# Expert places dealt out over the partitions by a permuted slot constant

**Profile.** The page is one execution under the profiler, slowest core; times in us unless marked ns, Lnnn a source line. Parts: engine busy times, 40 slices in busy tenths (PEclk is TensorE's granted clock), DMA queues, the critical chain, the costliest instruction groups (busy, mean ns, idle before and its releaser), DMA issues.

```text
span 348.2 us, 9551 instructions
## 1 busy us (share of the span) xinstructions
PE 301.8 (87%) x4283; PEld 245.3 (70%) x4283; DVE 88.6 (25%) x242; ACT 68.7 (20%) x153; POOL 44.0 (13%) x61
## 2 busy tenths in 40 slices
PE   0499992379999999999999999999999999987380
PEld 0288992269999999999999999999854445432120
DVE  0231656940020202020202020202021101101695
ACT  1254551001121212121212121211121101110141
POOL 4000010221020202020202020202022111110033
PEclk9999985559999999999999999999999999999785
DMA  7999999998999999999999999999999999983905
GB/s 235 401 420 423 421 419 423 354 280 303 328 393 351 418 360 417 377 411 372 415 369 408 361 401 337 418 372 418 370 413 368 377 381 421 415 338 150 409 8 241
DMA packets 21709, 126.16 MB, mean 362 GB/s; under 512 B 3135, under 2 KB 4175, under 8 KB 8864
## 3 DMA queue, kind: packets, MB, share of 16 engines
q1 hardware_dynamic: 17040, 111.94, 82.1%
q0 software_dynamic: 3904, 10.94, 9.2%
q10 hardware_dynamic: 720, 2.62, 2.2%
HBM read 118.42 MB, written 9.70 MB: 368 GB/s over the span
## 4 chain that ended last, share of the span: by engine, by line
PE 80%; DMA 11%; DVE 5%; ACT 1%; issue 1%; SPq 0%; POOL 0%; POOLq 0%; DVEq 0%; ACTq 0%
PE bank L1055 29%; PE bank L1052 18%; PE bank L1046 16%; DMA ring<-in_pool_w 4%; PE bank L1032 4%; PE bank L946 4%; PE bank L979 3%; DMA ring<-expert_parts 2%; DMA gx<-normed_rows,slots 2%; DMA expert_parts<-yrow,half_slots 2%; PE bank L1040 2%; PE bank L961 2%; PE bank L962 1%; ACT gx L485 1%; DVE h L912 1%; DVE h L904 1%
## 5 line engine op out<-in xcount | busy, mean ns | idle before, releaser
L1055 PE MATMUL bank<-ring,x_in 128*32 128x128 f32 x960 | 110.6, 276 | 0.0
L1052 PE MATMUL bank<-ring,x_in 128*32 128x384 f32 x960 | 109.3, 494 | 0.0
L1055 PEld LDWEIGHTS bank<-ring,x_in 128*32 128x32 f32 x960 | 104.3, 111 | 0.4
L817 DVE COPY yrow<-bank 32x128 f32<-32x128 f32 (+2 forms) x46 | 18.5, 402 | 142.3 <-PE bank L1055 103.0
L1055 PE MATMUL bank<-ring,act_in 128*32 128x128 f32 x480 | 54.0, 273 | 0.0
L1052 PE MATMUL bank<-ring,act_in 128*32 128x384 f32 x480 | 53.4, 486 | 0.0
L1055 PEld LDWEIGHTS bank<-ring,act_in 128*32 128x32 f32 x480 | 52.4, 110 | 0.0
L1046 PE MATMUL bank<-ring,x_in 128*32 128x256 f32 x768 | 44.4, 381 | 1.7 <-DMA ring<-in_w_up 1.7
L1052 PEld LDWEIGHTS bank<-ring,x_in 128*32 128x32 f32 x960 | 37.8, 111 | 3.1 <-issue 1.7
L1046 PEld LDWEIGHTS bank<-ring,x_in 128*32 128x32 f32 x768 | 24.3, 110 | 17.7 <-DMA ring<-in_w_up 2.5
L564 ACT ACTIVATE yrow<-bank 32x128 f32<-32x128 f32 (+2 forms) x46 | 16.5, 359 | 67.1 <-PE bank L1055 47.3
(11 more groups left out here) (132 smaller groups left out, 212.3 us busy)
## 6 DMA issues: line engine op xcount, KB each, us to landing
ring<-in_w_gate SPq DMA_DIRECT2D x32, 1024.0 KB, 13.2
ring<-in_w_up SPq DMA_DIRECT2D x32, 1024.0 KB, 14.9
ring<-in_w_down SPq DMA_DIRECT2D x32, 1024.0 KB, 16.2
ring<-expert_parts SPq DMA_DIRECT2D x4, 1024.0 KB, 9.5
h<-in_x ACTq DMA_DIRECT2D x4, 512.0 KB, 12.1
ring<-in_x_t SPq DMA_DIRECT2D x4, 512.0 KB, 16.1
normed_rows<-ring POOLq DMA_DIRECT2D x4, 512.0 KB, 9.6
out<-h SPq DMA_DIRECT2D x4, 512.0 KB, 2.6
```

The source lines that it names most:

```text
L817: ins = v.tensor_copy(yrow[rows_, e % 2, cols], src)
L1052: pe.matmul(dst[j * TILE:(j + 1) * TILE, 0:THREE], of_tile(j), w[:, 0:THREE], start=start, stop=stop)
L1055: last = pe.matmul(dst[CAP:P, j * QUARTER:(j + 1) * QUARTER], of_tile(j), w[:, THREE:HALF], start=start and j == 0, stop=stop, skip_group_ ...
```

**Old kernel.**

| | before |
|---|---|
| median of 3 runs | 349.17 us |
| the profiled execution's own time | 349.98 us |
| its span in the profile | 348.2 us |
| mean granted TensorE clock | 0.94 |
| TensorE matmul busy | 301.8 us (87%) |
| GpSimd busy | 44.0 us (13%) |
| bytes moved by DMA | 126.16 MB, mean 362 GB/s |
| of which software queue q0 (GpSimd's) | 10.94 MB in 3904 packets |
| chain that ended last: TensorE, DMA, VectorE | 80%, 11%, 5% |

**Reference program.**

```python
def reference(x, ...):                       # x: (1, 512, 1024) float32
    h = x
    h = h + pool_mixer(rmsnorm(h, mix_norm[0]), pool_w[0], pool_scale[0])
    hn = rmsnorm(h, ffn_norm[0])
    h = h + hier_moe(hn, ...)
    return rmsnorm(h, final_norm)

def hier_moe(xn, w_gr, b_gr, w_er, b_er, w_gate, w_up, w_down):
    gl = xt @ w_gr + b_gr                    # 4 groups
    gsel, pg = argmax(gl), softmax(gl)[gsel]
    el_sel = (xt @ w_er + b_er)[its group]   # 4 experts a group
    vals, idx = lax.top_k(el_sel, 2)
    wk = softmax(vals) * pg
    for each chosen expert e:                # two a token, 16 in all
        y += wk * ((silu(xt @ w_gate[e]) * (xt @ w_up[e])) @ w_down[e])
```

**Change tried.** Two constant blocks, which stand on every partition as a row of 128 numbers, get other numbers. `SLOT` held t in column t; it now holds (t mod 6) * 16 + t div 6 for the first 96 columns, and t for the rest. `HALF_SLOT` held t mod 64; with h = t mod 64 it now holds (h mod 4) * 16 + h div 4. So place p of an expert with 96 places lies on partition (p mod 16) * 6 + p div 16 instead of partition p, and place p of one with 64 places on partition (p mod 16) * 4 + p div 16 of each half. All that reads the constants (the gather's and scatter's row numbers, and the last weighting) follows them. No instruction is added, removed or resized.

```diff
     c = np.zeros((P, CONSTS), np.float32)
-    for n, block in ((IDENT, s == t), (BEFORE, s < t), (ONES, s >= 0), (SLOT, t), (HALF_SLOT, t % (P // 2))):
+
+
+    place = np.concatenate([(t[:, 0:CAP] % (CAP // 16)) * 16 + t[:, 0:CAP] // (CAP // 16), t[:, CAP:P]], 1)
+    half = t % (P // 2)
+    half_place = (half % (FEW // 16)) * 16 + half // (FEW // 16)
+    for n, block in ((IDENT, s == t), (BEFORE, s < t), (ONES, s >= 0), (SLOT, place), (HALF_SLOT, half_place)):
         c[:, n * P:(n + 1) * P] = block
```

**After the run.** Change in run time: -0.95%.

The changed kernel takes 345.49 us (median of 4 runs, 345.00 to 345.78) against 348.90 us beside it: a ratio of 0.9905, 95% interval 0.9881 to 0.9929, or 3.4 us less.

What follows compares the result with a forecast made beforehand. It took the first gather and last scatter to be the only indirect transfers on the path that ends last; with fewer weight waits, 0.8 + 0.8 + 0.9 = 2.5 us, 349.2 - 2.5 = 346.7 us, range 344.6 to 349.3.

Steps and rivals of the forecast that it cites:

- The first gather, 0.8 us: Ahead of the first expert: the gather, 7.47 us there, gets 0.8 us shorter as the busiest engine has less to do.
- The last scatter, 0.8 us: Ahead of the reading back: the scatter, 6.73 us there, gets 0.8 us shorter as its rows spread evenly.
- at most 1.9: Limit on the last scatter's gain, as the fastest scatter was taken to land in 4.8 us.
- fourteen: Gathers and scatters between the first gather and last scatter, said to hide behind TensorE.
- The waits for weights, 0.9 us: In the expert visits: a more even load takes away about half of TensorE's 1.9 us of waits for weights.
- The way to slower: First gather waits for 16 weight-busy engines, lands in 9.8 us; kernel ends at 351.5 us; chance of slower 0.10.

**Why the prediction was right, and where its sum was wrong.**

The prediction was 346.7 us, faster; the kernel takes 345.49. The direction and the root of it held: the change acts through the indirect transfers, by taking work off the busiest DMA engine. The gain was 3.4 us and not 2.5, and its terms were wrong one by one.

**The main cause.** Before the change, the rows of all gathers and scatters lay on the first partitions, and so, if partitions are dealt to engines in blocks, on the same DMA engines, which also carry their share of each weight unit. By the end these engines were some 4 us behind. The load of the last norm's weights took 15.8 us to land before and 10.0 after, and the last scatter, for which the reading back waits, 6.7 us before and 3.4 after. With the last four weight units left out, so that the queues were empty, that scatter took 2.7 us with the old places and 2.7 with the new: with the same rows, the queue had cost it 4.0 us. Counted from TensorE's first transposes to the end, those two kernels took 271.8 and 272.4 us, the kernel before 276.1 and 276.3 in two profiles, and the changed one 272.0. Most of the queue is built by the ten wide experts: with their places alone permuted the kernel reached 0.992 of its time and the scatter 4.4 us; with those of the last six alone it stayed at 0.9997 and 6.4 us. Dealing the wide experts over all blocks, but with as many rows on the busiest as before, left the scatter at 6.5 us and the late weights at 21.7 us.

The Trainium skill, in "DMA: Bandwidth & Descriptors", section "Why a DMA increments its semaphore by 16 and not by 1", says that a transfer runs on up to 16 engines that finish independently, and that one issued from GpSimd gets an increment from all 16. By that rule the slowest engine sets the landing; the runs agree, since 6.7 us became 2.7 with the same rows and less queued ahead. The same page, section "Queues, rings and completion order", has each engine take turns between the queues that have work for it. The trace agrees in part: before, most of the scatter's packets go out in the first 0.8 us, from 313.79 us, and the last ones only at 318, with packets of the other queue going out beside them; for 0.6 us from 315.7 only the other queue's go out. The trace does not record which engine moved a packet.

**The first gather, 0.8 us.** The step was that TensorE's wait for it, 2.5 us in the profile read, would shorten. That wait stood in only one of two profiles of the unchanged kernel, and in none of two others that have the same first gather (only the last six experts permuted; old places with four units less). There it landed in 4.0 to 4.2 us, while TensorE still had the slot sums to do. With the new places it landed in 3.6 to 3.8. So the term is about zero in seven of the eight profiles taken, and the 2.5 us are part of why the two profiled executions differ by 5.0 us and the medians by 3.4. The half-speed clock is another: it was 0.50 from 66 to 74 us in both kernels, and in the window from 74 to 82 us 0.78 in that profile and 0.91 after (0.90 in the second profile of before).

**The last scatter, 0.8 us and "at most 1.9".** This is the step that failed most: it gave 3.4 us between the two profiles first compared, and 2.8 against the second profile of before. The bound took "the fastest scatter" of the trace, 4.8 us, for fixed cost. That figure is the first reading back, which the view counts with the scatters; the fastest scatter took 5.0 us, with the DMA share at 0.82 while it ran. On idle engines the last scatter takes 2.7. And the step looked for the gain in the scatter's own rows, a quarter fewer on the busiest engine. The last scatter moves 0.23 MB, the rows of 56 tokens; dealt to the engines in equal blocks, as the prediction assumed, they give the busiest engine eight half rows before and eight after, so nothing was to be had there. The gain lay in the rows of the 31 indirect transfers before it. Thirty of them stand between the first gather and the last scatter, where the prediction speaks of fourteen and takes them to be hidden behind TensorE: hidden they are, but what they leave in the queue is not.

**The waits for weights, 0.9 us.** The reason given, that the engines with all the rows shared the weight stream, was the right one, but the prediction booked it as a side effect in the middle of the visits. Both waits, 1.7 and 0.2 us, stood in the last expert, between 310 and 322 us, and in the changed kernel there are none. In one profile of before they were off the path, since the reading back behind the scatter landed later still; in the other, a wait of 2.1 us and the half clock behind it made the last expert's results come 5.3 us later behind those of the expert before it than in the changed kernel (13.9 us and 8.6), and these set the end. The two ways overlap, so the terms can't be added.

**The way to slower** (the first gather waiting for 16 busy engines and landing in 9.8 us) did not occur: it landed in 3.6 us.

**What to carry to other kernels.**

Rows of an indirect transfer that are skipped move no bytes (the last scatter moved 0.23 MB, 56 of its 64 places), but where the real rows sit decides how evenly the DMA engines are loaded; deal them out so that the busiest engine gets no more than its share, as a token in every block wasn't enough here. Where a stream keeps all DMA engines busy, as here at a share of 1.01, a small unevenness need not be paid where it arises: here it piled up in the queue and was paid by the transfer on which the end waits. So look at issue to landing of the bulk stream over time, and at the shape of its tail. Take a fixed cost from a transfer on idle engines, not from the fastest one of a busy trace, check which transfers a view's minimum counts, and look at a second profile before a single wait of 2 us enters a sum.

**What the runs showed of the hardware.**

- A scatter of the few-token expert's rows (80 packets, 0.23 MB) took 2.7 us from issue to landing on idle engines, of which 0.98 us were GpSimd's own instruction. Behind the queue of the old places it took 6.2 and 6.7.
- The unevenness shows long before anything waits: gate weights issued from 200 to 240 us landed in 14.4 us before and 10.4 after, those issued from 240 to 260 us in 19.7 and 15.3, with TensorE busy throughout and the DMA share at 1.01 to 1.02 in both.
- In one execution a wait of 2.1 us of TensorE, until 313.35 us, stood ahead of a stretch of 6.8 us at a granted clock of 0.50 (from 314.49 us), and the last down product took 5.47 us. In another, a wait of 1.7 us at the same place was followed by full clock up to 324 us, and the same product took 3.84 us and a wait of 0.2.
- Which partitions belong to which engine was not measured; equal blocks in order fit all runs, and other layouts may too.
